# The mixer stage of a two-block network in another order: convolution, layer-norm mean, gates, variance, last halves, with the recurrence beside them

## The edit

TensorE convolves tile 3 right after half 11, makes the mean, then the gate products, then the variance, and only then halves 12 to 15. The mean and the variance go to other PSUM banks. ScalarE and VectorE take the matching order: square, gates, norm's root, then the recurrence's functions with the copies of halves 12 and 13 and the SiLU between them; the scans come after the norm's products. VectorE takes `scale_half(10)` five taps earlier.

```diff
--- before.py
+++ after.py
@@ -914,18 +914,17 @@
 
             def conv_mean():
 
-                pe.wait_ge(gact, 8)
                 pe.wait_ge(conv_k, 3)
                 pe.wait_ge(conv_kp, 1)
                 for t in range(4):
-                    last = nc.tensor.matmul(ps[2][:, 0:NL], onesm, CV[:, t, :], start=t == 0, stop=t == 3)
+                    last = nc.tensor.matmul(ps[1][:, NL:2 * NL], onesm, CV[:, t, :], start=t == 0, stop=t == 3)
                 last.then_inc(lnm, 1)
 
             def conv_variance():
 
                 for t in range(4):
                     pe.wait_ge(lns, t + 1)
-                    last = nc.tensor.matmul(ps[3][:, 0:NL], onesm, TH[:, t, :], start=t == 0, stop=t == 3)
+                    last = nc.tensor.matmul(ps[0][:, NL:2 * NL], onesm, TH[:, t, :], start=t == 0, stop=t == 3)
                 last.then_inc(lnm, 1)
 
             s0 = 2 * SLOT0[2, "w_in2"]
@@ -937,10 +936,9 @@
                 else:
                     plain_product(s)
                 if j == 11:
-                    lru_gates()
                     convolve(0)
                     conv_mean()
-                if j == 12:
+                    lru_gates()
                     conv_variance()
 
             s0 = 2 * SLOT0[2, "w_out2"]
@@ -1470,11 +1468,19 @@
             raw(11)
             first_taps(2)
 
+            for n, t in enumerate(PE_CONV):
+                act.wait_ge(conv_p, TAPS * (n + 1))
+                act.activation(CV[:, t, :], ps[n][:, NL:2 * NL], ACT.Identity, bias=vcol("conv_b", t)).then_inc(conv_kp, 1)
+            for t in range(4):
+                act.wait_ge(lnc, t + 1)
+                act.activation(TH[:, t, :], CV[:, t, :], ACT.Square).then_inc(lns, 1)
             for j in range(8):
                 t, g = j // 2, j % 2
                 act.wait_ge(gpe, j + 1)
                 act.activation((LA, LU)[g][:, t, :], ps[2 + (j % 4) // 2][:, 512 * (j % 2):512 * (j % 2) + 512],
                                ACT.Sigmoid, bias=vcol(("b_r", "b_i")[g], t)).then_inc(gact, 1)
+            act.wait_ge(lnm, 2)
+            act.activation(LNR, ps[0][:, NL:2 * NL], ACT.Sqrt, bias=epsc[:, 0:1], scale=2.0).then_inc(lnr, 1)
             act.wait_ge(r_lam, 1)
             for t in range(4):
                 act.wait_ge(gact, 2 * t + 1)
@@ -1482,24 +1488,16 @@
             for t in range(4):
                 act.wait_ge(lth, t + 1)
                 act.activation(LA[:, t, :], LA[:, t, :], ACT.Exp, scale=lam8[:, 7, t:t + 1]).then_inc(lexp, 1)
+            raw(12)
             for t in range(4):
                 act.wait_ge(lm2, t + 1)
                 act.activation(TH[:, t, :], TH[:, t, :], ACT.Sqrt).then_inc(lsq, 1)
-            for n, t in enumerate(PE_CONV):
-                act.wait_ge(conv_p, TAPS * (n + 1))
-                act.activation(CV[:, t, :], ps[n][:, NL:2 * NL], ACT.Identity, bias=vcol("conv_b", t)).then_inc(conv_kp, 1)
-            for t in range(4):
-                act.wait_ge(lnc, t + 1)
-                act.wait_ge(lscan, t + 1)
-                act.activation(TH[:, t, :], CV[:, t, :], ACT.Square).then_inc(lns, 1)
-            raw(12)
-            act.wait_ge(lnm, 2)
-            act.activation(LNR, ps[3][:, 0:NL], ACT.Sqrt, bias=epsc[:, 0:1], scale=2.0).then_inc(lnr, 1)
-            raw(13)
             for t in range(4):
                 act.wait_ge(lnn, t + 1)
                 act.activation(CV[:, t, :], CV[:, t, :], ACT.Silu, scale=vcol("ln_g", t), bias=vcol("ln_b", t))\
                    .then_inc(yconv, 1)
+            raw(13)
+            for t in range(4):
                 act.wait_ge(yconv, t + 1)
                 act.activation(in_blocks(MIX[0][:, t, :]), in_grid(CV[:, t, :]), ACT.Copy).then_inc(mix_hi, 1)
 
@@ -2137,11 +2135,18 @@
             convolve(1, 15, 20)
             short_convolution()
             scale_half(9)
-            convolve(1, 20, TAPS)
+            convolve(1, 20, 26)
             scale_half(10)
+            convolve(1, 26, TAPS)
             scale_half(11)
             convolve(2, 2, TAPS)
 
+            dve.wait_ge(lnm, 1)
+            for t in range(4):
+                nc.vector.scalar_tensor_tensor(out=CV[:, t, :], in0=ps[1][:, NL:2 * NL], scalar=-2.0, in1=CV[:, t, :],
+                                               op0=ALU.mult, op1=ALU.add).then_inc(lnc, 1)
+            dve.wait_ge(lnr, 1)
+            link(nc.vector.reciprocal(LNR, LNR))
             dve.wait_ge(gact, 8)
             dve.wait_ge(lconv, 4)
             for t in range(4):
@@ -2150,21 +2155,14 @@
                 nc.vector.scalar_tensor_tensor(out=TH[:, t, :], in0=LH[:, t, :], scalar=1.0, in1=TH[:, t, :],
                                                op0=ALU.add, op1=ALU.mult).then_inc(lm2, 1)
                 link(nc.vector.tensor_tensor(LU[:, t, :], LU[:, t, :], XR[:, t, :], ALU.mult))
+            scale_half(12)
+            for t in range(4):
+                dve.wait_ge(lns, t + 1)
+                nc.vector.tensor_tensor(CV[:, t, :], CV[:, t, :], LNR, ALU.mult).then_inc(lnn, 1)
             for t in range(4):
                 dve.wait_ge(lsq, t + 1)
                 link(nc.vector.tensor_tensor(LU[:, t, :], LU[:, t, :], TH[:, t, :], ALU.mult))
                 nc.vector.tensor_tensor_scan(LH[:, t, :], LA[:, t, :], LU[:, t, :], 0.0, ALU.mult, ALU.add).then_inc(lscan, 1)
-
-            dve.wait_ge(lnm, 1)
-            for t in range(4):
-                nc.vector.scalar_tensor_tensor(out=CV[:, t, :], in0=ps[2][:, 0:NL], scalar=-2.0, in1=CV[:, t, :],
-                                               op0=ALU.mult, op1=ALU.add).then_inc(lnc, 1)
-            scale_half(12)
-            dve.wait_ge(lnr, 1)
-            link(nc.vector.reciprocal(LNR, LNR))
-            for t in range(4):
-                dve.wait_ge(lns, t + 1)
-                nc.vector.tensor_tensor(CV[:, t, :], CV[:, t, :], LNR, ALU.mult).then_inc(lnn, 1)
             scale_half(13)
             for t in range(4):
                 dve.wait_ge(mix_hi, t + 1)
```

## The program it belongs to

```python
def _layernorm(x, g, b):
    xf = x.astype(jnp.float32)
    mu = jnp.mean(xf, axis=-1, keepdims=True)
    var = jnp.mean(jnp.square(xf - mu), axis=-1, keepdims=True)
    y = (xf - mu) * lax.rsqrt(var + EPS)
    return (y * g.astype(jnp.float32) + b.astype(jnp.float32)).astype(x.dtype)

def _conformer_conv(v, g, w_dw, b_dw, ln_g, ln_b):
    u = v * jax.nn.sigmoid(g)
    u = _causal_depthwise_conv(u, w_dw, b_dw)
    return jax.nn.silu(_layernorm(u, ln_g, ln_b))

def _rglru(x, w_r, b_r, w_i, b_i, lam):
    ...
    r = jax.nn.sigmoid(jnp.einsum('bshi,hij->bshj', xh, w_r).reshape(B, S, C) + b_r)
    i_g = jax.nn.sigmoid(jnp.einsum('bshi,hij->bshj', xh, w_i).reshape(B, S, C) + b_i)
    log_a = -LRU_C * r.astype(jnp.float32) * jax.nn.softplus(-lam.astype(jnp.float32))
    a = jnp.exp(log_a)
    u = jnp.sqrt(-jnp.expm1(2.0 * log_a)) * (i_g * x).astype(jnp.float32)
    ...
x = x + jnp.concatenate([y_conv, y_lru], axis=-1) @ w_out[i]
```

## Where the time went without the edit

| what | us |
|---|---|
| median of 3 runs (lowest, highest) | 3096.39 (3095.36, 3100.27) |
| the profiled execution, its span | 3092.11, 3090.2 |
| TensorE busy in the span | 2909.1 (94%) |
| mixer, chain that ended last: TensorE, mean of the layer norm (L921), from 2347.89 | 3.67 |
| the same: halves 13 to 15 (L594), ScalarE weighting for half 15 | 20.76 on TensorE, 2.44 on ScalarE |
| ScalarE: four tanh (L1481), four exp (L1484), four squares (L1494) | 2.55, 2.56, 2.42 |
| VectorE: reciprocal of the norm (L2164), four products after it (L2167), one scan (L2156) | 3.35, 2.50, 1.22 |
| VectorE: squaring, u and gated product before the scan (L2149, L2150, L2152), each | 0.69, 0.69, 0.68 |

### Profiler output for the unedited kernel

The page is one execution under the profiler, slowest core; times in us unless marked ns, Lnnn a source line. Parts: engine busy times, 40 slices in busy tenths (PEclk is TensorE's granted clock), DMA queues, the critical chain, the costliest instruction groups (busy, mean ns, idle before and its releaser), DMA issues.

```text
span 3090.2 us, 40562 instructions
## 1 busy us (share of the span) xinstructions
PE 2909.1 (94%) x16366; PEld 2150.5 (70%) x16366; DVE 958.3 (31%) x1409; ACT 936.5 (30%) x1591; POOL 828.2 (27%) x644
## 2 busy tenths in 40 slices
PE   6999889998999999989988989999989899999998
PEld 4887668887888888868767768888744744444443
DVE  2505550123111111160543123212487323232334
ACT  3226441123221122232643233222464211111131
POOL 3323223334222322442313444444410200000011
PEclk9999999998999999999999999999999899999999
DMA  5124321111111221212422222232220479999940
GB/s 206 56 71 162 111 89 62 61 62 43 67 59 56 69 68 51 78 41 79 149 83 68 89 95 82 83 103 94 88 87 27 198 286 403 409 401 409 401 189 27
DMA packets 62184, 406.48 MB, mean 132 GB/s; under 512 B 7233, under 2 KB 8657, under 8 KB 18161
## 3 DMA queue, kind: packets, MB, share of 16 engines
q1 hardware_dynamic: 57600, 393.77, 34.3%
q0 software_dynamic: 1872, 6.72, 0.6%
q10 hardware_dynamic: 2592, 4.30, 0.4%
HBM read 402.66 MB, written 2.10 MB: 131 GB/s over the span
## 4 chain that ended last, share of the span: by engine, by line
PE 80%; issue 8%; DVE 4%; ACT 4%; POOL 3%; ACTq 0%; DMA 0%; POOLq 0%; DVEq 0%
PE ps L585 45%; PE ps L1025 7%; PE ps L1048 4%; PE ps L752 3%; POOL half_slots L1617 3%; PE ps L779 3%; PE ps L733 3%; PE ps L1067 2%; PE ps L1095 2%; PE ps L991 2%; PE ps L621 2%; PE ps L594 1%; PE ps L912 1%; PE ps L610 1%; DVE expert_parts L2336 1%
## 5 line engine op out<-in xcount | busy, mean ns | idle before, releaser
L585 PE MATMUL ps<-h_parts,half_slots 128*128 128x512 f32 (+1 forms) x5952 | 1164.7, 357 | 38.2 <-POOL half_slots L1617 14.5
L585 PEld LDWEIGHTS ps<-h_parts,half_slots 128*128 128x128 f32 x5952 | 983.9, 190 | 219.1 <-issue 31.2
L1617 POOL TENSOR_TENSOR half_slots<-ring,half_slots 128x1024 fp32r<-128x1024 f32 (+3 forms) x280 | 599.8, 2143 | 1082.3 <-ACT half_slots L1162 1081.9
L1162 ACT ACTIVATE half_slots<-ring 128x1024 fp32r<-128x1024 f32 (+3 forms) x280 | 267.5, 956 | 1269.3 <-PE ps L585 1258.3
L585 PE MATMUL ps<-hidden_parts,half_slots 128*128 128x512 f32 (+1 forms) x1584 | 305.1, 355 | 0.0
L585 PEld LDWEIGHTS ps<-hidden_parts,half_slots 128*128 128x128 f32 x1584 | 261.0, 188 | 43.6
L585 PE MATMUL ps<-y_parts,half_slots 128*128 128x512 f32 (+1 forms) x1152 | 228.5, 358 | 9.9 <-DVE y_parts L1938 9.7
L1025 PE MATMUL ps<-second_block,scratch 128*64 128x512 f32 x1024 | 223.3, 594 | 1.3 <-ACT scratch L1547 0.9
L585 PEld LDWEIGHTS ps<-y_parts,half_slots 128*128 128x128 f32 x1152 | 192.2, 191 | 44.1 <-issue 11.7
L1025 PEld LDWEIGHTS ps<-second_block,scratch 128*64 128x64 f32 x1024 | 74.6, 137 | 142.7 <-issue 142.7
L1991 DVE TENSOR_TENSOR first_block<-ps,first_block 128x768 f32<-128x768 f32 (+1 forms) x44 | 36.3, 824 | 434.0 <-PE ps L585 434.0
(11 more groups left out here) (312 smaller groups left out, 2983.5 us busy)
## 6 DMA issues: line engine op xcount, KB each, us to landing
second_block<-experts SPq DMA_DIRECT2D x192, 1024.0 KB, 9.0
ring<-stream SPq DMA_DIRECT2D x146, 1024.0 KB, 4.8
ring<-stream SPq DMA_DIRECT2D x16, 768.0 KB, 4.2
ring<-stream SPq DMA_DIRECT2D x16, 640.0 KB, 3.9
ring<-stream SPq DMA_DIRECT2D x16, 512.0 KB, 3.7
first_block<-bias POOLq DMA_DIRECT2D x16, 384.0 KB, 4.4
second_block<-w_gate SPq DMA_DIRECT2D x4, 1024.0 KB, 7.8
X<-xT ACTq DMA_DIRECT2D x8, 256.0 KB, 9.2
```

What stands on the lines that cost most here:

```text
L585: last = nc.tensor.matmul(ps[s % 2][:, a:b], part(x, s)[:, k, :], parts[y][:, tile + k, a:b], start=start and k == 0 and n == 0, stop=stop ...
L1162: act.activation(part(0, s), raw_half(s), ACT.Copy).then_inc(hi_done, 1)
L1617: nc.gpsimd.tensor_tensor(part(1, s), raw_half(s), part(0, s).bitcast(fp32), ALU.subtract)\
```

## On the chip

The kernel needs nearly the same time, 0.28% less.

The changed kernel took 3089.66 us (median of 18 runs, 3085.45 to 3093.10) against 3097.23 us for the kernel before on the same chips (18 runs): a ratio of 0.9972, 95% interval 0.9966 to 0.9979 (the two medians alone divide to 0.9976, within the interval). The profiled execution took 3087.52 us.

A forecast was written before the change was run, and what follows sets the result against it. The mixer's last-ending path was taken to run over TensorE to w_out's wait for the recurrence; 17.4 us gained at the convolution's start, less 9 lost, left about 8.4, giving 3088.0 us, between 3082.5 and 3095.0.

The forecast's parts named there:

- The convolution was to start 17.4 us earlier: TensorE, tile 3 in the mixer: the convolution starts at about 2302.9 instead of 2320.25 and ends near 2329.7.
- VectorE's third convolution to end 3.4 us earlier: VectorE, ahead of the mean: with half 10 scaled five taps earlier it ends near 2329.6 instead of 2333.0.
- 9 us were to be lost again: From convolution to the first recurrence tile of w_out: about 52 us instead of 43, leaving about 8.4 of 17.4 us.
- two more tables: ScalarE, after gates and variance: two more table loads of 1.28 us than before.
- the weighting for half 15: ScalarE, before the recurrence's first tile: this work of 2.44 us ends near 2367.
- The upper figure: First recurrence tile of w_out at 2382.5 rather than 2380, with one scaling stretched by GpSimd's split.
- The way to the other side: VectorE's last work: GpSimd's split stretches six operations by 2.1 us each, 12.6 us in all; time about 3100.
- the recurrence's last: TensorE, end of the mixer: the recurrence tile for which the product with w_out waits until 2389.89.
- The gain was to last to the end: After the mixer: the product with w_out releases the experts' loads, so about 8.4 us remain, giving 3088.

## Afterwards

### Why the prediction was right

The forecast was 3088.0 us, 3082.5 to 3095.0, faster; the kernel took 3089.66 us against 3097.23 us, a ratio of 0.9972 (0.9966 to 0.9979). The time was right; two of its steps missed and are named below.

The main cause is that TensorE gets through the recurrence's gates in 7.57 us instead of 17.55 us, because the convolution now fills the time until ScalarE is free for them. Before, it made four gate products and stood 8.02 us until ScalarE, which had itself stood 8.23 us for VectorE's scaling of half 10 and then had the work on the halves and the first convolution taps ahead of it, emptied their bank, and made the other four at a granted clock of 0.59 of 2.4 GHz, partly at 1.2 GHz. Now the convolution and the mean run first; at the gates ScalarE is free, the wait is 0.47 us, and the second four take 3.67 us instead of 6.09 us, at a granted clock of 1.00. The gates give 9.98 us. The w_out product then waits longer for the recurrence, 4.67 us instead of 2.28 us just ahead of its first tile; that end of the stretch is 2.37 us longer. From the end of half 11 to that tile, called the stretch here, the time fell from 87.19 to 79.35 us. With the new orders but the scaling of half 10 left late, the gates took 7.58 us as well and the kernel took 3089.44 and 3089.46 us in two runs, in time not to be told from the whole change, though the stretch was 83.8 us.

Step by step:

- The convolution was to start 17.4 us earlier and VectorE's third convolution to end 3.4 us earlier, so that neither waits for the other. Counted from half 11 it was 17.55 and 3.60 us, and the two ended within 0.1 us of each other. With the scaling of half 10 put back in the changed kernel, TensorE stood 3.64 us ahead of the mean, for VectorE. What the forecast did not say is how much of the stretch hangs on this small move: alone in the kernel before it shortened the stretch by 4.45 us (0.9987 in time, 0.9977 to 0.9997, with a median only 0.93 us lower), more than the 3.39 us that the new orders add to it. The trace before had it: the chain to the second four gates ran through VectorE's scaling of half 10. In the changed kernel its worth in time is open: with half 10 put back, 0.9974 (0.9964 to 0.9984) and 0.9980 (0.9971 to 0.9988), against 0.9972 (0.9966 to 0.9979) with it.
- Of the earlier start 9 us were to be lost again, because the recurrence is no longer hidden: it was 17.55 - 7.84 = 9.71 us. Most of that is the 7.57 us of gates, which did not vanish but moved behind the convolution.
- ScalarE was to load two more tables: this step missed, it was one. The exp took the table of the tanh ahead of it, and the weighting for half 15 ended at 2365.2 on the clock of the profile before, not near 2367. The section "Table sets: the hidden batching unit" of "ScalarE: Activation LUTs" in the Trainium skill puts tanh both with exp and with sigmoid; the trace agrees, with 1.28 us of load ahead of tanh and none ahead of exp, where before tanh followed sigmoid without a load.
- The upper figure for the recurrence's first tile had one scaling stretched by GpSimd's split of weights: this step missed too. Two VectorE products on the chain were stretched from 0.68 us, the scaling of half 15 to 2.47 us, as foreseen, and a product of the recurrence with its gelu to 2.84 us, which was not. Its 2.16 us more stand against 1.28 us less for the table, and the rest of the upper figure's sum was about 1.3 us too long, so the first tile came at 2382.05 on the clock of the profile before (2387.03 less the 4.98 us by which half 11 ended later), inside the 2380 to 2382.5 of the forecast, in part by luck: errors offset each other. The way to the other side, six operations stretched by 2.1 us each and a time of about 3100 us, did not come: two were stretched, both on the chain; before there were also two, one of them on the chain. "GPSIMD Engine Reference" of the Trainium skill, section "Specifications", says that GpSimd's SBUF interfaces are shared with VectorE, with contention for VectorE instructions with two SBUF inputs; the trace agrees: these products have two such inputs, and each ended 0.56 us after the split beside it.
- The tile for which w_out waits until 2389.89 before the change is called the recurrence's last at one place of the forecast; it is the first, as the forecast has it further on: VectorE begins the first of the four lower parts at 2389.15, and it takes 0.69 us. The sum does not hang on it.
- The gain was to last to the end. The expert loop did keep its length (496.3 us from its first to its last weight load, in both profiles), and from the end of half 11 to the end of the span it was 787.5 us before and 778.0 and 781.1 us in two profiles after. Of the other parts behind the stretch, the router part, from the first router product to the first expert product, varied from 40.7 to 43.8 us between profiles; so a gain of a few microseconds in the mixer can be read from the trace but only roughly from the time.

That the new order of TensorE works only with those of the other engines was tested: the kernel before with the convolution put ahead of the gates, and nothing else, took 3102.66 us, 1.0017 (1.0008 to 1.0027), because TensorE then stood 14.29 us ahead of the mean for ScalarE, which was busy with the recurrence. And the variance has to stand ahead of half 12: with it behind half 12 in the changed kernel, the stretch was 6.85 us longer and the time 3095.58 us, as the root came 6.86 us later and ScalarE's and VectorE's chain behind it with it.

### What to carry to other kernels

Before filling a wait in the middle of an engine's work, ask whether the engine that releases the next wait must change its order too; here, without that, the 8.02 us wait came back as one of 14.29 us. Where two engines meet, look at which of them comes last: here moving one operation five taps earlier on VectorE shortened the stretch by 4.45 us, the reordering by another 3.39 us. Between executions that differ by microseconds anyway, measure a local change over a stretch with fixed ends.

### What the runs showed of the hardware

- With half 10 scaled late, a wait of 3.64 us ahead of the layer norm's mean cost TensorE more than its length. Its granted clock over the eight matmuls that followed was 0.67 of 2.4 GHz, so part of them ran at 1.2 GHz, and 1.00 over the next eight; after a wait of 0.87 us it was 1.00 at once. Over the eight matmuls behind waits of 4.42, 8.02 and 14.29 us, in other runs, it was 0.69, 0.59 and 0.64. The mean took 5.24 us instead of 3.51 us, by start times.
- A VectorE product of 0.68 us with two inputs took 1.8 to 2.2 us more beside a GpSimd split of 2.3 to 2.9 us, and ended shortly after it. That the split causes it was seen side by side and not tested by taking the split away.
- The same instructions ahead of the mixer ended between 2302.70 and 2312.00 us in eight profiles, while the stretch behind them, to the recurrence's first tile of w_out, repeated within 0.05 us in the two kernels that were profiled twice.
